# Expert gates in the eviction, one first norm, and twelve modulation tiles elsewhere

### What does this kernel compute?

```python
# first block: norms of x and mem, three attentions, gates, then a product-key expert layer
h = rms_norm(x, g_mix); mem_h = rms_norm(mem, g_mem)
...
# second block, two layers; c and c_ctx give six modulations of width 1024 per layer
for i in range(2):
    mod_l = split(silu(c) @ ada_w[i] + ada_b[i], 6)        # the same for mod_c from c_ctx
    h_lat = modulate(rmsnorm(x, norm_mix_g[i]), mod_l[0], mod_l[1])
    o_ctx, o_lat = (mlstm_mixer, retention_mixer)[i](...)
    x = x + mod_l[2] * o_lat
    h_lat = modulate(rmsnorm(x, norm_ffn_g[i]), mod_l[3], mod_l[4])
    x = x + mod_l[5] * expert_choice_ffn(h_lat, ...)       # 16 experts, each takes its top 32 of 256 tokens
    # layer 0 does the same to ctx with mod_c
return rmsnorm(x, final_norm_g)

def expert_choice_ffn(h, router, w_gate, w_up, w_down):
    gate, idx = top_k(swapaxes(softmax(h @ router), 1, 2), 32)
    xs = h[bidx, idx]
    hid = silu(xs @ w_gate) * (xs @ w_up)                  # per expert
    return zeros_like(h).at[bidx, idx].add((hid @ w_down) * gate[..., None])
```

### Which lines change?

- The gate of the experts is spread to rows in the router's block, on ScalarE and TensorE (`diag`, `gate_rows`). VectorE now evicts each expert's result and multiplies it by the gate; ScalarE did the eviction. The scattered sums are added to the tokens directly, and the accumulator, `row_gates` and the last pass over the tokens are gone.
- The two first norms are one call of `norm_transpose`, with one reciprocal root; the first four weight loads are issued in its block, after the blocks of the constants and the loads of `mem`, `x` and the columns.
- Of the twenty modulation tiles beside the latent units, eight stay; four go into the head norm that follows; eight go into the heads of the retention, one per head, with one PSUM bank in place of two.
- `rsqrt` has three steps of three instructions in place of four steps of four.

```diff
-FIRST_MODS = 4
+FIRST_MODS, BESIDE_HEADS, NEXT_MODS = 4, 12, 16
...
-    modulations(FIRST_MODS, len(ada))
+    modulations(FIRST_MODS, NEXT_MODS)
     tiles("a_out", d["mlstm_w_out_2"][0], 0, D)
     experts("moe0", 0)
     tiles("b_in", d["ret_w_in_2"][0], 0, 4096)
+    modulations(NEXT_MODS, len(ada))
     tiles("b_out", d["ret_w_out_2"][0], 0, D)
     experts("moe1", 1)
...
-    for _ in range(4):
+    for _ in range(3):
         st(eng, eng.tensor_tensor(tmp, r, r, ALU.mult))
-        st(eng, eng.tensor_tensor(tmp, tmp, v, ALU.mult))
-        st(eng, eng.tensor_scalar(tmp, tmp, -0.5, 1.5, ALU.mult, ALU.add))
-        st(eng, eng.tensor_tensor(r, r, tmp, ALU.mult))
+        st(eng, eng.scalar_tensor_tensor(out=tmp, in0=tmp, scalar=-0.5, in1=v, op0=ALU.mult, op1=ALU.mult))
+        st(eng, eng.scalar_tensor_tensor(out=r, in0=tmp, scalar=1.5, in1=r, op0=ALU.add, op1=ALU.mult))
...
             sp.dma_start(k.cols[:], d["columns"]).then_inc(k.loaded["columns"], 16)
-            issue(k, sp, EARLY)
...
-    norm_transpose(k, "mem", [mem[:, t, :] for t in range(TT)], mn, mht, [(k.col("g_mem"), None)],
-                   needs="mem")
-    norm_transpose(k, "x1", [k.x[:, t, :] for t in range(TT)], xn, k.ht, [(k.col("g_mix"), None)],
-                   needs="x")
+    norm_transpose(k, "first", rows_of(mem) + rows_of(k.x), rows_of(mn) + rows_of(xn), [mht, k.ht],
+                   [(k.col("g_mem"), None), (k.col("g_mix"), None)], EARLY, needs=("mem", "x"))
...
     # latent_scan
-    mods = Modulations(k, 20992, FIRST_MODS, Modulations.TILES, (5, 6), k.ps[:, 7, :])
-    N, M = len(heads.UNITS), Modulations.TILES - FIRST_MODS
+    mods = Modulations(k, 20992, FIRST_MODS, NEXT_MODS, (5, 6), k.ps[:, 7, :])
+    N, M = len(heads.UNITS), BESIDE_HEADS - FIRST_MODS
...
     # head_finish, when it is given mods
             act.activation(gate, gate, func).then_inc(opened, 1)
+            if mods:
+                for a in range(BESIDE_HEADS, NEXT_MODS):
+                    mods.scalar(act, a)
+
+        if mods:
+            @block.tensor
+            def _(pe):
+                for a in range(BESIDE_HEADS, NEXT_MODS):
+                    mods.tensor(pe, a, a > BESIDE_HEADS)
+                mods.turn_rows(pe, NEXT_MODS - 1)
...
     # experts, the router's block
+            for s in range(S):
+                for c in range(C):
+                    j = C * s + c
+                    pe.wait_ge(diag_made, j + 1)
+                    pe.matmul(k.ps[:, 4 + 2 * s + c // 4, P * (c % 4):P * (c % 4) + P], k.ones[:], diag[j % 4],
+                              start=True, stop=True).then_inc(gate_full, 1)
             pe.wait_ge(ranked, 1)
...
+            for s, (seq, _) in enumerate(sets):
+                for c in range(C):
+                    j = C * s + c
+                    if j >= 4:
+                        act.wait_ge(gate_full, j - 3)
+                    act.activation(diag[j % 4], k.ident[:], ACT.Copy, scale=k.mod[:, layer, 5 * C + c, seq:seq + 1])\
+                       .then_inc(diag_made, 1)
+            act.wait_ge(gate_full, C * S)
+            for s in range(S):
+                for b in range(PER if S > 1 else 1):
+                    at = slice((b * S + s) * N, (b * S + s) * N + N) if S > 1 else slice(0, P)
+                    for half in range(2):
+                        act.activation(gate_rows[at, 512 * half:512 * half + 512], k.ps[at, 4 + 2 * s + half, :],
+                                       ACT.Copy).then_inc(gate_kept, 1)
...
     # experts, the loop: ScalarE, then VectorE
-                    act.wait_ge(y_full, e + 1)
-                    for q in range(Q):
-                        act.activation(ys[M * b:M * b + M, q * W:q * W + W], k.ps[M * q:M * q + M, 3, 0:W],
-                                       ACT.Copy).then_inc(y_kept, 1)
...
+            def gated(e, b):
+                dve.wait_ge(y_full, e + 1)
+                for q in range(Q):
+                    dve.tensor_tensor(ys[M * b:M * b + M, q * W:q * W + W], k.ps[M * q:M * q + M, 3, 0:W],
+                                      gate_rows[M * q:M * q + M, q * W:q * W + W], ALU.mult).then_inc(y_kept, 1)
...
+                    if b:
+                        gated(e - 1, b - 1)
                     dve.wait_ge(silu_d, e + 1)
                     dve.wait_ge(u_full, e + 1)
...
+                gated(group * PER + PER - 1, PER - 1)
                 for j in range(2 * NT):
                     dve.wait_ge(c_full, group * (2 * NT) + j + 1)
-                    out = acc[:, j // 2, 512 * (j % 2):512 * (j % 2) + 512]
-                    if steady:
-                        dve.tensor_tensor(out, out, k.ps[:, 4 + j % 2, :], ALU.add).then_inc(c_added, 1)
-                    else:
-                        dve.tensor_copy(out, k.ps[:, 4 + j % 2, :]).then_inc(c_added, 1)
+                    out = tiles[j // 2][:, 512 * (j % 2):512 * (j % 2) + 512]
+                    dve.tensor_tensor(out, out, k.ps[:, 4 + j % 2, :], ALU.add).then_inc(c_added, 1)
...
-    gates = work(k, 10240, S * D).rearrange("p (s d) -> p s d", s=S)
-    row_gates(k, f"{name}_rows", layer, 5, [s for s, _ in sets], gates)
-    with nc.Block(no_gpsimd_drain=True) as block:
-        @block.vector
-        def _(dve):
-            st = k.step_v.after
-            for t in range(NT):
-                st(dve, dve.tensor_tensor(acc[:, t, :], acc[:, t, :], gates[:, t // TT, :], ALU.mult))
-                st(dve, dve.tensor_tensor(tiles[t], tiles[t], acc[:, t, :], ALU.add))
...
     # retention, the heads: ScalarE, then TensorE
                 if h:
                     store(h - 1)
+                    mods.scalar(act, NEXT_MODS + h - 1)
...
                 last.then_inc(o_full, 1)
+                mods.tensor(pe, NEXT_MODS + h)
+            mods.turn_rows(pe, Modulations.TILES - 1)
```

More of the change, by code:

```diff
@@ L317, in _, with norm_transpose @@
             pool.wait_ge(made, 7)
-def norm_transpose(k, name, tiles, xn, ht, affine, upto=0, needs=None, clear=None):
+def norm_transpose(k, name, tiles, xn, hts, affine, upto=0, needs=(), clear=None):
     nc = k.nc
@@ L329, in _ @@
             st = k.step_v.after
-            if needs:
-                dve.wait_ge(k.loaded[needs], 16)
             for t in range(n):
-                st(dve, dve.scalar_tensor_tensor(out=xn[:, t, :], in0=tiles[t], scalar=1.0, in1=tiles[t],
+                if needs and t % TT == 0:
+                    dve.wait_ge(k.loaded[needs[t // TT]], 16)
+                st(dve, dve.scalar_tensor_tensor(out=xn[t], in0=tiles[t], scalar=1.0, in1=tiles[t],
                                                  op0=ALU.mult, op1=ALU.mult, accum_out=ss[:, t:t + 1]))
@@ L337, in _ @@
             for t in range(n):
-                dve.tensor_scalar(xn[:, t, :], tiles[t], r[:, t:t + 1], None, ALU.mult).then_inc(normed.sem, 1)
+                dve.tensor_scalar(xn[t], tiles[t], r[:, t:t + 1], None, ALU.mult).then_inc(normed.sem, 1)
         @block.tensor
@@ L347, in _ @@
                         pe.wait_ge(*normed.at(t + 1))
-                    last = pe.transpose(k.ps[:, c % 4, t * P:(t + 1) * P], xn[:, t, c * P:(c + 1) * P], k.ident[:])
+                    last = pe.transpose(k.ps[:, c % 4, t * P:(t + 1) * P], xn[t][:, c * P:(c + 1) * P], k.ident[:])
                 last.then_inc(full.sem, 1)
@@ L357, in _ @@
                 for s, (scale, shift) in enumerate(affine):
-                    a, b = s * T, s * T + T
-                    last = act.activation(ht[:, c, a:b], k.ps[:, c % 4, a:b], ACT.Identity,
+                    last = act.activation(hts[s][:, c, :], k.ps[:, c % 4, s * T:s * T + T], ACT.Identity,
                                           scale=scale[:, c:c + 1], bias=0.0 if shift is None else shift[:, c:c + 1])
@@ L368, in norm_transpose, with rows_of @@
     normed.base, full.base, free.base = normed.base + n, full.base + C, free.base + C
+def rows_of(buf):
+    return [buf[:, t, :] for t in range(buf.shape[1])]
 def gemm(k, name, tiles, evac, upto, engine="act", banks=4, beside=None, between=None, behind=None,
@@ L491, in scalar @@
             act.wait_ge(self.turned, i - 1)
-        act.activation(self.res[i % 2], self.k.ps[:, self.banks[i % 2], :], ACT.Copy).then_inc(self.kept, 1)
+        act.activation(self.res[i % 2], self.k.ps[:, self.banks[i % len(self.banks)], :], ACT.Copy).then_inc(self.kept, 1)
     def vector_start(self, dve):
@@ L503, in vector_start, with vector_end @@
         dve.tensor_tensor(self.sc, self.sc, k.col("cvec"), ALU.mult).then_inc(self.done, 1)
-    def vector_end(self, dve):
+    def vector_end(self, dve, first=None, last=None):
         k = self.k
-        dve.wait_ge(self.turned, self.last - self.first)
+        first, last = first or self.first, last or self.last
+        dve.wait_ge(self.turned, last - self.first)
         for layer in range(2):
-            n0, n1 = (4 * min(max(a - 12 * layer, 0), 12) for a in (self.first, self.last))
```

(68 more changed lines are left out.)

### Where does the old version spend its time?

One profiled execution on the slowest core, in us unless ns is written; L12 is line 12 of the kernel. 1 busy time (PEld: TensorE's weight loads), 2 busy tenths in 40 slices (PEclk: granted clock), 3 DMA queues, 4 the chain that ended last, 5 costly groups with the idle time before them and its releaser, 6 DMA issues. The chain is left out here.

```text
span 3220.3 us, 27206 instructions
## 1 busy us (share of the span) xinstructions
PE 2285.0 (71%) x9958; PEld 1125.5 (35%) x9958; DVE 1317.4 (41%) x2666; ACT 488.2 (15%) x974; POOL 800.0 (25%) x883
## 2 busy tenths in 40 slices
PE   5956697857747665569967798888869866556554
PEld 3534333724313222234544332222345433222222
DVE  3357434779996777752552211101131242000002
ACT  1223101112201111121221200000110322000000
POOL 2333432457777777720100000000000000000000
PEclk9986698979868767789978799999979987887887
DMA  8986999799999999974941099999912212999995
GB/s 299 381 305 219 358 393 341 263 356 389 380 344 383 355 352 358 362 286 167 345 178 53 35 410 410 410 410 410 401 71 79 79 36 105 409 409 409 410 410 233
DMA packets 294471, 966.20 MB, mean 300 GB/s; under 512 B 22369, under 2 KB 23521, under 8 KB 294241
## 3 DMA queue, kind: packets, MB, share of 16 engines
q1 hardware_dynamic: 182754, 562.20, 45.0%
q0 software_dynamic: 111616, 402.71, 33.5%
HBM read 896.67 MB, written 68.16 MB: 300 GB/s over the span
## 5 line engine op out<-in xcount | busy, mean ns | idle before, releaser
L2262 PE MATMUL ps<-big 128*32 128x256 f32 (+1 forms) x4608 | 584.4, 514 | 238.8 <-DMA big<-in_moe_w_up_dram 90.3
L414 PE MATMUL ps<-big 128*128 128x512 f32 (+2 forms) x1904 | 677.7, 517 | 31.0 <-PEq L873 7.3
L1773 PE MATMUL ps<-big 128*128 128x512 f32 x512 | 337.8, 805 | 226.7 <-ACT big L1791 122.1
L414 PEld LDWEIGHTS ps<-big 128*128 128x128 f32 (+1 forms) x1904 | 363.2, 194 | 338.6 <-issue 309.8
L2262 PEld LDWEIGHTS ps<-big 128*32 128x32 f32 (+1 forms) x4608 | 223.2, 134 | 583.1 <-issue 278.4
L1826 DVE SCALAR_TENSOR_TENSOR big<-big 128x1024 f32<-128x1024 f32 x256 | 313.7, 1227 | 97.3 <-DMA big<-peer_rows,big 84.3
L1724 POOL DMA_INDIRECT big<-in_peer_v_dram,big x256 | 298.5, 1166 | 132.4 <-issue 71.3
L1717 POOL DMA_INDIRECT big<-peer_rows,big x256 | 286.0, 1117 | 99.5 <-issue 77.8
L2339 DVE TENSOR_TENSOR big<-big,ps 128x512 f32<-128x512 f32 (+1 forms) x32 | 17.7, 554 | 714.4 <-PE ps L2262 686.0
L1773 PEld LDWEIGHTS ps<-big 128*128 128x128 f32 x512 | 118.7, 250 | 409.2 <-issue 276.2
L583 POOL DMA_DIRECT2D peer_rows<-big x256 | 150.0, 593 | 325.6 <-DVE big L595 304.1
(11 more groups left out here) (306 smaller groups left out, 1987.0 us busy)
## 6 DMA issues: line engine op xcount, KB each, us to landing
big<-in_moe_w_gate_dram SPq DMA_DIRECT2D x64, 2048.0 KB, 23.4
big<-in_moe_w_up_dram SPq DMA_DIRECT2D x64, 2048.0 KB, 23.6
big<-in_moe_w_down_dram SPq DMA_DIRECT2D x64, 2048.0 KB, 23.7
big<-in_peer_u_t_dram POOLq DMA_DIRECT2D x64, 1024.0 KB, 11.6
peer_rows<-big POOLq DMA_DIRECT2D x256, 256.0 KB, 6.9
big<-in_ada_w_dram SPq DMA_DIRECT2D x24, 2048.0 KB, 8.0
big<-in_mlstm_w_in_dram SPq DMA_DIRECT2D x12, 2048.0 KB, 15.4
big<-in_w_in_dram SPq DMA_DIRECT2D x8, 2048.0 KB, 19.8
```

Of the source, the lines that this page charges most:

```text
L414: last = pe.matmul(bank(i), lhsT, rhs, start=(j == 0), stop=(j == len(t.pairs) - 1))
L1773: last = pe.matmul(k.ps[:, 4 + 2 * t + half, :], diag[n // 2 % 4], v_buf[n % NV][:, 512 * half:512 * half + 512], start=(n < PER and n % G ...
L2262: last = pe.matmul(k.ps[q * M:q * M + M, bank, 0:W], lhsT(kc), w4[s][:, c, q * W:q * W + W], start=(kc == 0), stop=(kc == C - 1), skip_gro ...
```

### What were the times without the change?

| what | value |
|---|---|
| time, median of 3 runs | 3197.55 us (3197.54 to 3204.49) |
| profiled execution: its own time, its span | 3222.0 us, 3220.3 us |
| TensorE, VectorE, ScalarE, GpSimd busy | 2285.0, 1317.4, 488.2, 800.0 us |
| moved by DMA over the span | 966.20 MB, mean 300 GB/s |
| 0 to 15 us | TensorE idle, DMA 326 GB/s |
| 15 to 30 us | TensorE busy 4.2 us, VectorE 7.2 us, DMA 381 GB/s |
| latent units, about 1525 to 1640 us | DMA 226 GB/s in the first 20 us, then 364 |
| their head norm, 1640 to 1665 us | TensorE busy 2.5 of 25 us, VectorE 21.2 us |
| a stretch of the first experts, 2250 to 2300 us | TensorE busy 42.6 of 50 us, DMA 410 GB/s |
| after the last expert weights, 3185 to 3200 us | TensorE busy 11.3 us, DMA 0 GB/s |
| to the end, 3200 to 3220.3 us | VectorE busy 13.0 us, TensorE 0.7 us |

### Faster or slower?

New time over old: 0.9846, so faster.

| | median, us | runs | ratio to before, 95% interval |
|---|---|---|---|
| before | 3201.02 | 3197.54 to 3204.58 | |
| changed | 3153.55 | 3145.53 to 3154.71 | 0.9846 [0.9824, 0.9869] |

The change saves some 48 us; 75 were forecast. The profiled executions differ more, by 70 us of span (3220.3 and 3150.4), so the first trace of before holds about 20 us that its timed runs do not.

A forecast was written before the change was run, and what follows sets the result against it. Bounds differ by place: TensorE and a full queue beside the latent units, weights in the steady loop. Terms -27 + 10 - 25 - 13 + 2 - 13 - 9 = -75 gave 3122 us, range 3090 to 3155.

The forecast's parts named there:

- The term for the latent units: Latent units: taking twelve modulation tiles away frees TensorE and transfers, so 115 us become about 88, 27 saved.
- eight tiles in the retention's heads: Retention's heads: ScalarE evicts a tile before later exponentials and TensorE gets 3 us more per head; 10 us charged.
- gates in the eviction, both experts: Ends of both experts: row gates and last pass fall away, saving 25 and 13 us; 2 us added beside the ranking.
- first norm and order of the loads: Start: the queue idles from 30 to 45 us; tokens first and one norm save about 13 us.
- shorter reciprocal roots: Some eight exposed chains: seven fewer small steps of 0.19 us per reciprocal root save 9 us.
- the chain between the engines: Latent units after the tiles leave: bound by their chain through VectorE, ScalarE and GpSimd, some 5.5 us each.
- the 88 us that the forecast named: Latent units: their forecast time with twelve tiles fewer, down from 115 us.
- the 2 us beside the ranking: Router's block: the gate chain moves beside the ranking, 2 us added.

### Why was the prediction right or wrong?

The forecast was 3122 us, with a range of 3090 to 3155; the change measured 3153.55 us against 3201.02 before. The kernel became faster beyond the noise, ratio 0.9846 [0.9824, 0.9869], but by 1.5 percent: where less than 2 percent counts as the same, the chance of 0.94 that was given to faster went to the wrong outcome. That the time lies in the range at all, in its last two microseconds, is partly luck. The term for the latent units had the wrong sign and missed by 41 us, and some 22 us of this were made up by the roots and the start, which measured more than was forecast.

**Main cause of the outcome.** Most of the gain comes from stretches in which nothing else ran: the gates moved into the eviction, the single norm at the start, and the shorter roots. With all these and the modulation tiles left where they were, the kernel took 3130.92 us, ratio 0.9773, 70 us less than before. Moving twelve tiles away gave 22.6 us of that back, because TensorE's granted clock fell beside the latent units (0.98 to 0.69 in their last 95 us) and because the retention's heads waited for the tiles.

| term | forecast, us | measured, us | by |
|---|---|---|---|
| latent units with twelve tiles fewer, four of them under the head norm | -27 | +13.6 | stage 151.3 to 164.9 |
| eight tiles in the retention's heads | +10 | +11.8 | stretch 77.0 to 88.8 |
| gates in the eviction, both experts | -36 | -29 (21 to 37) | kernel with the gates alone |
| first norm and order of the loads | -13 | -17, give or take 10 | kernel with and without it |
| shorter reciprocal roots | -9 | -27, give or take 10 | kernel with and without it |

**The units beside fewer tiles: wrong, and this is the step that failed.** The forecast said that twelve tiles free 36 us of TensorE and over 60 us of transfers, and that the units then run at the chain between the engines, 5.5 us each. It gave no working for the 5.5 us, and it left the clock out: beside twenty tiles TensorE was busy for 88.9 of 95 us, at a granted clock of 0.98. Without the tiles TensorE waits before every second unit until VectorE has made the unit's weights (its scores times its decays), 22.1 us in all where it was 3.5, and the clock it is granted falls. In the timeline of the changed kernel (start, length, engine and line, idle before), a pair of units in 17.1 us:

```profile
1525.70 1.83 PE L1396 MATMUL ps<-big 128*128 128x129 f32 x14
...
1529.51 1.28 DVE L1434 TENSOR_TENSOR big<-big,ps 128x256 f32<-128x256 f32 x4 [1.07 <-POOL big L1412]
...
1530.85 2.37 PE L1396 MATMUL ps<-big 128*128 128x129 f32 x14 [2.69 <-DVE big L1434]
...
1533.15 3.78 PE L1377 MATMUL ps<-big 64*128 64x256 f32 x8
...
1536.86 1.86 PE L528 MATMUL ps<-big 128*128 128x2 f32 x8
...
1538.65 3.59 PE L544 MATMUL ps<-big 128*2 128x512 f32 x16
1542.17 0.69 PE L1384 MATMUL ps<-big,ident 16*128 16x256 f32 x2
1542.80 1.83 PE L1396 MATMUL ps<-big 128*128 128x129 f32 x14
```

The outputs of a unit (L1396) take 1.83 us. Then TensorE idles for 2.69 us until VectorE has weighed the next unit (L1434). The next outputs begin at the full clock and lose it on the way (2.37 us), and what follows runs at the low one: scores 3.78, the turn of a tile 1.86, the tile 3.59. Behind the tile the clock is back, and the next pair begins at 1.83 again. The windows of these stretches show both levels (the last three numbers of a line are granted clock, DMA share and GB/s):

```profile
1525.20:1531.90 6.70, 4.00 (x27) 3.15 (x28) 4.92 (x17) 1.53 (x2) 0.91 (x2) 1.00 0.86 293
1532.00:1542.10 10.10, 10.10 (x39) 5.60 (x37) 2.33 (x9) 0.95 (x1) 0.91 (x2) 0.50 0.03 10
1542.30:1549.00 6.70, 4.01 (x27) 3.15 (x28) 4.92 (x17) 1.55 (x2) 0.91 (x2) 1.00 0.82 288
```

With twelve blocks of products on data that were there anyway in place of the tiles that left, the same work reads:

```profile
1529.18 1.83 PE L1396 MATMUL ps<-big 128*128 128x129 f32 x14
1530.94 1.99 PE L1377 MATMUL ps<-big 64*128 64x256 f32 x8
1532.86 1.05 PE L528 MATMUL ps<-big 128*128 128x2 f32 x8
1533.85 1.90 PE L544 MATMUL ps<-big 128*2 128x512 f32 x16
```

That kernel gives TensorE 38.9 us more to do, no transfers and no evictions, and its stage is 14.0 us shorter (150.9 against 164.9); the kernel takes 3138.7 us in place of 3153.55. More work in less time is the clock's doing: the mean of the same score products went from 607 to 410 ns. Stretches of 10 us of the changed kernel show the two levels, 0.50 (1.2 GHz) and 1.00 (2.4 GHz), mixed, and how a busy TensorE hides them:

```profile
1476.00:1486.00 10.00, 7.42 (x29) 6.18 (x29) 6.25 (x20) 1.90 (x2) 1.98 (x5) 0.50 0.01 2
1486.00:1496.00 10.00, 7.95 (x46) 4.78 (x45) 4.50 (x16) 1.55 (x2) 1.65 (x4) 0.92 0.39 130
...
1516.00:1526.00 10.00, 10.00 (x37) 5.30 (x37) 1.52 (x6) 0.71 (x2) 0.91 (x2) 0.54 0.00 0
...
1556.00:1566.00 10.00, 7.31 (x42) 3.44 (x35) 4.78 (x16) 1.55 (x2) 0.91 (x2) 0.84 0.56 193
1566.00:1576.00 10.00, 10.00 (x41) 5.92 (x39) 2.56 (x10) 0.95 (x1) 0.91 (x2) 0.50 0.05 17
```

At 0.54 TensorE is busy for all of 10 us with 37 records; in the kernel before it did 70 to 77 in such a stretch at 1.00:

```profile
1553.00:1563.00 10.00, 9.90 (x70) 7.01 (x70) 6.64 (x23) 3.09 (x4) 1.84 (x4) 1.00 1.05 392
1563.00:1573.00 10.00, 9.91 (x77) 5.99 (x77) 6.61 (x24) 2.70 (x4) 0.92 (x2) 1.00 1.05 386
```

The Trainium skill, in TensorE: Matmul & The Clock Gate, section on HAM oscillation, describes a like shape with waits for transfers: bursts of products between waits, each next burst started at the low clock. The trace agrees in part: the wait here was for VectorE, 2.69 us, and the burst behind it began at the full clock and lost it on the way, so that the scores took 3.78 us in place of 1.99.

What stays open is what eight tiles would take at a full clock without added work. With blocks of half the size, in the eight units without a tile, the clock was 0.81 and the units took 127.3 us in place of 140.0; no run shows the 88 us that the forecast named. By an estimate from the rows above, a pair of units without the 4.8 us that the low clock added to its products would take 12.3 us, and sixteen units 98; by it, the chain too was priced some 10 us low. The traces do not show either how little idling brings the clock down. With the half blocks it fell to 0.50 behind a stretch in which TensorE was busy for 5.83 of 6.6 us:

```profile
1531.30:1537.90 6.60, 5.83 (x41) 3.67 (x38) 4.51 (x15) 1.55 (x2) 0.91 (x2) 1.00 0.79 271
1538.10:1548.10 10.00, 10.00 (x41) 6.26 (x40) 2.63 (x10) 0.95 (x1) 0.91 (x2) 0.50 0.07 25
```

**The retention's heads: right.** The forecast charged 10 us because ScalarE evicts a tile before it starts later exponentials and TensorE gets more to do per head. The stretch grew by 11.8 us. Before, one head took 4.94 us, with the exponentials (L2462) started as soon as VectorE's sum (L2507) was done:

```profile
2575.58 2.19 ACT L2462 ACTIVATE big<-big,small 128x1024 f32<-128x1024 f32 x2 [1.18 <-DVE big L2507]
...
2580.52 2.19 ACT L2462 ACTIVATE big<-big,small 128x1024 f32<-128x1024 f32 x2 [1.18 <-DVE big L2507]
```

In the changed kernel they start after the copy of the tile (L495), which waits for its product (L544), and a head takes 6.32 us:

```profile
2496.17 0.60 ACT L495 ACTIVATE big<-ps 128x512 f32<-128x512 f32 x1 [1.75 <-PE ps L544]
2496.66 2.18 ACT L2506 ACTIVATE big<-big,small 128x1024 f32<-128x1024 f32 x2
...
2502.48 0.60 ACT L495 ACTIVATE big<-ps 128x512 f32<-128x512 f32 x1 [2.26 <-PE ps L544]
2502.98 2.17 ACT L2506 ACTIVATE big<-big,small 128x1024 f32<-128x1024 f32 x2
```

Eight heads times 1.38 us are 11 us.

**The gates: right in kind, a fifth too high.** The forecast was 25 us behind the first experts, 13 behind the second and 2 added beside the ranking. With the gates alone the kernel became 29 us faster (21 to 37 by the interval, so 36 is not excluded), and its trace shows 20.1 and 11.0. The last pass had about the price that was read: in a second trace of the kernel before, its four instructions behind the second experts take 5 us (3176.13 to 3181.14). The loop indeed stayed at 410 GB/s (2211 to 2261 us of the changed kernel), and the 2 us beside the ranking did not appear (40.3 us from the norm to the gather, 41.8 before).

**The start: right in size, wrong in part of its cause.** The forecast was 13 us, because tokens and weights arrive together and two norms follow each other. VectorE began the first square at 16.76 us before and at 6.01 after, but not because the tokens came later: they landed 5.5 us after their issue before and 5.2 after. Before (the first line gives KB and us to landing):

```profile
big<-in_mem_dram SPq DMA_DIRECT2D x1, 1024.0 KB, 5.5
...
6.02 10.21 SPq L257 DMA_DIRECT2D big<-in_w_in_dram  x2
16.76 1.23 DVE L333 SCALAR_TENSOR_TENSOR big<-big 128x1024 f32<-128x1024 f32 x1 [16.76 <-PEq L293]
```

After:

```profile
big<-in_mem_dram SPq DMA_DIRECT2D x1, 1024.0 KB, 5.2
...
6.01 1.23 DVE L332 SCALAR_TENSOR_TENSOR big<-big 128x1024 f32<-128x1024 f32 x1 [6.01 <-DMA big<-in_mem_dram]
```

Before, VectorE's wait ended with the block of the constants (L293). SyncE, which issues the transfers, issued the four weight loads in that block and was done with this at 16.2 us, so the block, and not the transfer of the tokens, held VectorE back. In the changed kernel these loads are issued in the block of the norm, and VectorE waits for the tokens alone. The first weight product starts 17.2 us earlier (at 24.6 us, at 41.8 before). With the shorter roots, but two norms and the old order, it starts at 38.8 us, so 14.3 us are the order's and the single norm's; no run parts these two. The whole kernel gained 17 us by them, give or take 10.

**The roots: the size was off.** One root took 3.57 us from its first step to the scaling (19.50 to 23.07 in the first norm) and takes 2.18 now (11.43 to 13.61): 1.4 us each, about as the forecast had it with seven steps of 0.19. Eight roots of seven such steps are 10.6 us and not the 9 that it wrote, and the kernel before runs thirteen roots, so 18 us are the most that their own time can give. The kernel with the new root measured 27 us below the one without, give or take 10. Their traces also differ by more than the roots in them: by 6.3 us in the product-key experts, which hold one root, and by 6.7 us in the stretch behind the latent head norm, where the granted clock differed (below). How much of the 27 is the root's was not settled.

### What carries over to other kernels?

Work that fills TensorE's waits is not always a burden on the stage: before it is moved away, ask what TensorE will do in its place, and price the stage that is left at a clock that may fall (0.69 here), not at that of the full stage (0.98). A stretch in which one engine finishes while nothing else runs, at the end of a stage or of the program, is the safest place to save: the gates moved out of it gave 29 us of the forecast 36. Before a late start is put down to a transfer, look at what ended the wait: here it was the end of a block that held the issue of other loads. And a single trace of a program of 3 ms can be 20 us off in one stage; a second trace of the same kernel shows which differences belong to the change.

### What did the runs show of the hardware that was not expected?

- Busy is not fast: TensorE was busy for the whole of a 10 us stretch at a granted clock of 0.54 and did 37 records, where 70 to 77 were done at 1.00. A count of records, or the mean of one group (scores 607 ns against 395), shows it; the busy share doesn't.
- Products whose results nobody reads shortened a stage: 38.9 us of them took the latent stage from 164.9 to 150.9 us.
- The stretch from the latent head norm to the first experts' norm took 81.0 us in three traces and 85.7 to 87.8 us in five. The granted clock in its row-gate products (TensorE spreads the gates to rows) tells them apart: at 1.00 a product took 301 to 302 ns, at 0.50 to 0.64 it took 416 to 445. The changed kernel, then the kernel before:

```profile
1638.30:1645.10 6.80, 5.73 (x32) 4.20 (x32) 3.73 (x15) 3.74 (x15) 0.00 (x0) 1.00 0.00 1
...
1671.30:1679.60 8.30, 8.30 (x29) 6.51 (x28) 3.73 (x13) 3.89 (x14) 0.00 (x0) 0.50 0.00 0
```

  The four tiles under the head norm do not decide it: the kernel with the gates and the shorter root has none there and shows 81.0 us, and the one with the half blocks has them and shows 86.5. Of the difference to the kernels with the old root, 1.4 us is the root's.
